# Experts with their one-hot products in one stretch, and a third layer whose first head starts from an unnormalised pair

**Profile.** The page is one execution under the profiler, slowest core; times in us unless marked ns, Lnnn a source line. Parts: engine busy times, 40 slices in busy tenths (PEclk is TensorE's granted clock), DMA queues, the critical chain, the costliest instruction groups (busy, mean ns, idle before and its releaser), DMA issues.

```text
span 2814.0 us, 30178 instructions
## 1 busy us (share of the span) xinstructions
PE 2651.1 (94%) x12176; PEld 1979.9 (70%) x12176; DVE 1516.8 (54%) x2830; ACT 1014.4 (36%) x1744; POOL 15.3 (1%) x20
## 2 busy tenths in 40 slices
PE   7989998889997999989999999889999999999998
PEld 6867677634445565668778888757778878778786
DVE  6257756457665498865354444656533233344534
ACT  5344445321113222224333233246643244432222
POOL 0000000000000000000000000000000000000000
PEclk9889999989998999999999999889999999999999
DMA  5411102399963210213212222122112423213120
GB/s 157 93 37 40 31 31 75 134 403 386 420 264 119 57 29 23 90 60 117 91 61 91 92 88 90 47 75 90 60 61 95 107 69 89 76 60 117 63 90 30
DMA packets 179968, 296.04 MB, mean 105 GB/s; under 512 B 26224, under 2 KB 122992, under 8 KB 171632
## 3 DMA queue, kind: packets, MB, share of 16 engines
q1 hardware_dynamic: 176304, 282.52, 28.9%
q0 software_dynamic: 2304, 8.39, 0.8%
q10 hardware_dynamic: 1216, 3.15, 0.3%
HBM read 288.79 MB, written 4.19 MB: 104 GB/s over the span
## 4 chain that ended last, share of the span: by engine, by line
PE 60%; DVE 6%; ACT 3%; issue 1%; DVEq 0%; ACTq 0%
PE ps L317 16%; PE ps L319 16%; PE ps L318 16%; PE ps L325 7%; PE ps L2017 2%; PE ps L331 1%; DVE ps L1942 1%; PE ps L340 1%; PE ps L2114 1%; PE ps L2044 0%; PE ps L384 0%; DVE x L2280 0%; DVE arena L2277 0%; DVE t L355 0%; ACT L2720 0%
## 5 line engine op out<-in xcount | busy, mean ns | idle before, releaser
L303 DVE TENSOR_TENSOR ws0l<-w,ws0h 128x1024 fp32r<-128x1024 f32 (+1 forms) x125 | 135.8, 1086 | 134.5 <-ACT ws0h L295 132.6
L303 DVE TENSOR_TENSOR ws1l<-w,ws1h 128x1024 fp32r<-128x1024 f32 (+2 forms) x125 | 134.8, 1079 | 131.5 <-ACT ws1h L295 131.5
L295 ACT ACTIVATE ws1h<-w 128x1024 fp32r<-128x1024 f32 (+2 forms) x125 | 117.3, 938 | 147.6 <-PE ps L319 142.0
L303 DVE TENSOR_TENSOR ws2l<-w,ws2h 128x1024 fp32r<-128x1024 f32 (+1 forms) x93 | 104.7, 1125 | 99.4 <-ACT ws2h L295 99.4
L295 ACT ACTIVATE ws0h<-w 128x1024 fp32r<-128x1024 f32 (+1 forms) x125 | 117.9, 943 | 103.7 <-PE ps L319 103.7
L1942 DVE SCALAR_TENSOR_TENSOR ps<-arena,ps 128x512 f32<-128x512 f32 x224 | 150.9, 748 | 0.0
L325 PE MATMUL ps<-arena 128*128 128x512 f32 (+11 forms) x440 | 134.7, 482 | 1.6 <-ACT t L762 1.1
L317 PE MATMUL ps<-hpc_hi,ws1h 128*128 128x512 f32 x320 | 128.0, 400 | 6.5 <-DVE ws1l L303 4.4
L317 PE MATMUL ps<-hpc_hi,ws2h 128*128 128x512 f32 x328 | 130.8, 399 | 1.5 <-issue 1.5
L318 PE MATMUL ps<-hpc_lo,ws2h 128*128 128x512 f32 x328 | 128.8, 393 | 0.0
L319 PE MATMUL ps<-hpc_hi,ws2l 128*128 128x512 f32 x328 | 128.7, 392 | 0.0
(11 more groups left out here) (565 smaller groups left out, 6184.1 us busy)
## 6 DMA issues: line engine op xcount, KB each, us to landing
w<-in_w_gate_up SPq DMA_DIRECT2D x32, 2048.0 KB, 11.6
w<-in_w_in SPq DMA_DIRECT2D x39, 1024.0 KB, 5.7
w<-in_w_down SPq DMA_DIRECT2D x32, 1024.0 KB, 12.5
w<-in_w_ff SPq DMA_DIRECT2D x16, 2048.0 KB, 8.3
w<-in_w_in SPq DMA_DIRECT2D x12, 2048.0 KB, 8.1
w<-in_w_in SPq DMA_DIRECT2D x48, 512.0 KB, 5.3
w<-in_w_branch SPq DMA_DIRECT2D x6, 2048.0 KB, 8.0
w<-in_w_out SPq DMA_DIRECT2D x4, 2048.0 KB, 8.0
```

Source lines behind the costliest of these rows:

```text
L295: A_(e).activation(pair_of(t)[0], tiles[t][1], ACT.Copy).then_inc(*e.inc(hi, ("hi", t)))
L303: e.go.tensor_tensor(p[1], tiles[t][1], p[0].bitcast(F32), ALU.subtract).then_inc(*e.inc(lo, ("lo", t)))
```

**Old kernel.**

| what | value |
|---|---|
| median of the runs | 2817.32 us (2815.51 to 2817.87) |
| profiled execution: own time / span | 2815.97 / 2814.0 us |
| TensorE busy over the span | 2651.1 us, 94% |
| VectorE busy over the span | 1516.8 us, 54% |
| ScalarE busy over the span | 1014.4 us, 36% |
| experts, 579 to 846 us: TensorE busy / granted clock / DMA share | 261.48 us / 0.98 / 0.89 |
| third layer, 1825.2 to 1835.9 us: TensorE busy / granted clock | 0.00 us / 0.50 |
| third layer, 1835.9 to 1847.3 us (gate products): TensorE busy / granted clock | 11.36 us / 0.81 |
| third layer, 1847.3 to 1858.2 us: TensorE busy / granted clock | 10.90 us / 1.00 |
| third layer, 1858.2 to 1863.0 us: TensorE busy / granted clock | 1.82 us / 1.00 |

**Reference program.**

```python
def hier_moe(h, w_group, b_group, w_expert, b_expert, w_gate_up, w_down):
...
    def run(args):
        xb, e = args
        gate, up = jnp.split(xb @ w_gate_up[e], 2, axis=-1)
        return (jax.nn.silu(gate) * up) @ w_down[e]

    y_buf = lax.map(run, (buf.reshape(n_blocks, MOE_BLOCK, d), blk_expert)).reshape(n_blocks * MOE_BLOCK, d)
    y = jax.ops.segment_sum(y_buf[dest] * w_s[:, None].astype(h.dtype), tok_s, num_segments=n_tok)
    return y.reshape(bsz, L, d)
...
def hybrid_layer(x, norm_g, w_in, conv_w, ml_bi, ml_bf, ml_norm_g, fox_bf,
                 pool_w, pool_scale, w_branch, w_out):
    B, S, _ = x.shape
    h = rmsnorm_3(x, norm_g)
    proj = jnp.einsum('bsd,dn->bsn', h, w_in)
    (aq, ak, av, ao, az, ai, af, bq, bk, bv, bz, bf, cu, cz, gates) = jnp.split(proj, SPLIT_POINTS_3, axis=-1)

    qk = jax.nn.silu(causal_depthwise_conv(jnp.concatenate([aq, ak], axis=-1), conv_w))
    aq, ak = jnp.split(qk, 2, axis=-1)
    hA = mlstm_chunkwise(aq.reshape(B, S, ML_HEADS, ML_HEAD_DIM),
                         ak.reshape(B, S, ML_HEADS, ML_HEAD_DIM),
                         av.reshape(B, S, ML_HEADS, ML_HEAD_DIM),
                         ai + ml_bi, af + ml_bf)
...
```

**Change tried.** In the experts all eight parts of the block before come after the gate and up products, in banks 0, 1, 3, 4, 5, 6, 7 and again 3; VectorE's additions follow the gating product `up`. In the third layer a second pair, x times the gain without the normalisation (`hpU`), is made while x gets its last addition; the sum of squares goes to bank 2, with the gate products of the part before between its parts; the six tiles of the first head use `hpU`, and the row of reciprocal roots, spread in the middle of the first tile and copied by ScalarE to `r9`, is multiplied in as VectorE takes the gates and the six tiles (`take0`). The normalised pair `hp3` is made in steps between them and is used from the second head on. The gate chain has one addition and two memsets less and works on negated rows. The first tap of the convolution moves from VectorE to ScalarE for all four heads, and the weights of the first head are requested before the gate's constants.

```diff
+        BACK = [ps[j] for j in (0, 1, 3, 4, 5, 6, 7, 3)]
...
-            def turn_x(bb):
+            def turn_x(bb, before):
                 e.wait_ge(*(in_xg if bb < NMAIN else in_xh)[bb % 2](("x", bb)))
                 for c in range(2):
+                    e.wait_ge(*dv(("xm", before, c)))
...
+                    e.wait_ge(*dv(("xm", bb - 1, 5 + c)))
...
             def back(bb, d):
 
-                n = 8 * bb + d
                 e.wait_ge(*dv(("onehot", bb)))
-                e.wait_ge(*dv(("y", bb, d // 4)))
-                e.wait_ge(*dv(("xm", (n - 3) // 8, (n - 3) % 8)))
-                products(e, ps[3 + n % 3][:], [(y_[:, P * d:P * d + P], onehot[bb % 2][:]) for y_ in (yo_hi, yo_lo)], ("cb", bb, d))
+                e.wait_ge(*dv(("y", bb, 0 if d < 4 else 1)))
+                e.wait_ge(*(dv(("xm", bb, 2)) if d == 7 else dv(("xm", bb - 1, 7))))
+                products(e, BACK[d][:], [(y_[:, P * d:P * d + P], onehot[bb % 2][:]) for y_ in (yo_hi, yo_lo)], ("cb", bb, d))
...
-                behind = {2: (0, 1, 2), 5: (3, 4, 5), 7: (6, 7)} if bb > b0 else {}
                 for k in range(8):
                     two_products(e, ps[2], xgT[bb % 2][:, k, :], [moe_w[2 * bb + r][0][1][:, k, :] for r in range(2)],
                                  k == 0, k == 7, ("gu", bb))
-                    for d in behind.get(k, ()):
+                if bb > b0:
+                    for d in range(8):
                         back(bb - 1, d)
...
-                old = range(8) if bb > b0 else ()
-                for d in old[0:3]:
-                    add(bb - 1, d)
                 if bb + 2 < b1:
                     place(e, bb + 2)
-                for d in old[3:6]:
-                    add(bb - 1, d)
                 up(bb)
-                for d in old[6:8]:
-                    add(bb - 1, d)
+                if bb > b0:
+                    for d in range(8):
+                        add(bb - 1, d)
...
-        n9 = Norm("n9", 8, D, tm[0], tm[1:3], roots[0], ps[6])
+        n9 = Norm("n9", 8, D, tm[0], tm[1:3], roots[0], ps[2])
+        r9 = tm[2]
...
-            for k in range(8):
-                e.wait_ge(*dv(("x8", k)))
-                pe_gram(e, n9, k, x[:, k, :])
-            pe_spread(e, n9)
...
             act_root(e, n8)
+            e.tile_end = tG + 1
+            act_hi(e, tG + 1)
+            for k in range(8):
+                e.wait_ge(*dv(("x8", k)))
+                e.go.activation(hpU[0][:, k, :], x[:, k, :], ACT.Copy, scale=vcol("norm_g_3", k)).then_inc(*e.inc(ev, ("hpU", k)))
...
             dve_fold(e, n8, 7)
-            add_norm(e, n8, yF, "norm_mlp_post_2", "x8")
+            def lowU(k):
+                e.wait_ge(*ev(("hpU", k)))
+                e.go.scalar_tensor_tensor(out=hpU[1][:, k, :], in0=x[:, k, :], scalar=vcol("norm_g_3", k),
+                                          in1=hpU[0][:, k, :].bitcast(F32), op0=ALU.mult, op1=ALU.subtract).then_inc(*e.inc(dv, ("hpU", k)))
+            add_norm(e, n8, yF, "norm_mlp_post_2", "x8", lowU)
+            e.tile_end = len(tiles) - 1
+            dve_lo(e, tG + 1)
             dve_diagonal(e, n9)
+            dve_lo(e, tG + 2)
             dve_recip(e, n9)
-            dve_row(e, n9)
...
+        hpU = (at("hpu_hi", 96 * KB, [P, 8, 512], F32R), at("hpu_lo", 112 * KB, [P, 8, 512], F32R))
...
         def gates_pe(e):
+
+            def rows(k):
+                e.wait_ge(*dv(("hpU", k)))
+                for j, (c0, m) in enumerate(((0, 4), (4, 12))):
+                    e.go.matmul(ps[j][0:m, :], gate_hi[:, k, c0:c0 + m], hpU[0][:, k, :], start=k == 0, stop=False)
+                    e.go.matmul(ps[j][0:m, :], gate_hi[:, k, c0:c0 + m], hpU[1][:, k, :], start=False, stop=False)
+                    i = e.go.matmul(ps[j][0:m, :], gate_lo[:, k, c0:c0 + m], hpU[0][:, k, :], start=False, stop=k == 7)
+                    if k == 7:
+                        i.then_inc(*e.inc(mm, ("tile", tG) if j else "ig"))
+
...
-            for j, (c0, m) in enumerate(((0, 4), (4, 12))):
-                for k in range(8):
-                    e.wait_ge(*dv(("hp3", k)))
-                    e.go.matmul(ps[j][0:m, :], gate_hi[:, k, c0:c0 + m], hp3[0][:, k, :], start=k == 0, stop=False)
-                    e.go.matmul(ps[j][0:m, :], gate_hi[:, k, c0:c0 + m], hp3[1][:, k, :], start=False, stop=False)
-                    i = e.go.matmul(ps[j][0:m, :], gate_lo[:, k, c0:c0 + m], hp3[0][:, k, :], start=False, stop=k == 7)
-                i.then_inc(*e.inc(mm, ("tile", tG) if j else "ig"))
+            for k in range(8):
+                e.wait_ge(*dv(("x8", k)))
+                pe_gram(e, n9, k, x[:, k, :])
+                if k:
+                    rows(k - 1)
+            rows(7)
...
-            norm_split_act(e, hp3, "hp3", tm[4:7])
+            e_ = tm[1]
+
+            def tap0(q):
+                e.wait_ge(*dv(("M", "ev", q, 0)))
+                e.go.activation(hb3[1][:, q, :], raws[q % 2][:, 0:512], ACT.Copy, scale=conv3[:, channel(0, q), 0:1]
+                                ).then_inc(*e.inc(ev, ("M", "tap0", q, 0)))
+
...
             act_hi(e, tG + 2)
-            e_ = tm[1]
+            e.wait_ge(*mm(("n9", "row")))
+            e.go.activation(r9[:], n9.bank[:], ACT.Copy).then_inc(*e.inc(ev, "r9"))
+            e.wait_ge(*in_g3("g3"))
             e.wait_ge(*dv("zf"))
             e.go.activation(e_[0:12, :], tm[0][0:12, :], ACT.Abs).then_inc(*e.inc(own_a))
             e.wait_ge(*e.last)
-            e.go.activation(e_[0:12, :], e_[0:12, :], ACT.Exp, scale=-1.0).then_inc(*e.inc(ev, "zexp"))
-            e.wait_ge(*dv("z1"))
-            e.go.activation(e_[0:12, :], e_[0:12, :], ACT.Ln).then_inc(*e.inc(ev, "zln"))
+            e.go.activation(e_[0:12, :], e_[0:12, :], ACT.Exp, scale=-1.0).then_inc(*e.inc(own_a))
+            act_hi(e, tG + 3)
+            e.wait_ge(*e.last)
+            e.go.activation(e_[0:12, :], e_[0:12, :], ACT.Ln, bias=1.0).then_inc(*e.inc(ev, "zln"))
+            tap0(0)
+            high(0)
+            act_hi(e, tG + 4)
+            tap0(1)
+            act_hi(e, tG + 5)
+            tap0(2)
             e.wait_ge(*dv("Am"))
             e.go.activation(ig[0:4, :], ig[0:4, :], ACT.Exp, scale=-1.0).then_inc(*e.inc(ev, "floor"))
+            act_hi(e, tG + 6)
+            tap0(3)
+            for k in range(1, 3):
+                high(k)
+            act_hi(e, tG + 7)
+            for q in range(4):
+                b = hb3[1][:, q, :]
+                e.wait_ge(*dv(("M", "cv", 0, q)))
+                e.go.activation(b, b, ACT.Silu).then_inc(*e.inc(ev, ("M", "silu", 0, q)))
+            for k in range(3, 8):
+                high(k)
+
+        def conv3_dve(e, hh, q):
+
+            r, o, ch = raws[q % 2], hb3[(hh + 1) % 2][:, q, :], channel(hh, q)
+            e.wait_ge(*ev(("M", "tap0", q, hh)))
+            for k in range(1, 4):
+                if k > 1:
+                    e.wait_ge(*e.last)
+                e.go.scalar_tensor_tensor(out=o, in0=r[:, k:k + 512], scalar=conv3[:, ch, k:k + 1], in1=o, op0=ALU.mult,
+                                          op1=ALU.add).then_inc(*e.inc(dv if k == 3 else own_v, ("M", "cv", hh, q) if k == 3 else None))
+
+        def take0(e, q):
+
+            e.wait_ge(*mm(("tile", ml_t[0][q])))
+            dst = tm[7][:]
+            if q < 4:
+                e.wait_ge(*dv(("M", "cv", 0, q - 2)))
+                dst = raws[q % 2][:, 3:515]
+            e.go.tensor_tensor(dst, SM.bank(q, 0)[:], r9[:], ALU.mult).then_inc(*e.inc(dv, ("M", "ev", q, 0)))
...
-            norm_split_dve(e, n9, "norm_g_3", hp3, "hp3", tm[4:7])
-            e.tile_end = len(tiles) - 1
-            dve_lo(e, tG + 2)
             g, z, e_ = e.go, tm[0], tm[1]
+
+            def norm(k0, k1):
+                for k in range(k0, k1 + 1):
+                    if k < k1:
+                        e.wait_ge(*dv(("hp3", k - 3)))
+                        g.scalar_tensor_tensor(out=tm[4 + k % 3][:], in0=x[:, k, :], scalar=vcol("norm_g_3", k), in1=r9[:], op0=ALU.mult,
+                                               op1=ALU.mult).then_inc(*e.inc(dv, ("hp3", "u", k)))
+                    if k > k0:
+                        e.wait_ge(*ev(("hp3", k - 1)))
+                        g.tensor_tensor(hp3[1][:, k - 1, :], tm[4 + (k - 1) % 3][:], hp3[0][:, k - 1, :].bitcast(F32), ALU.subtract
+                                        ).then_inc(*e.inc(dv, ("hp3", k - 1)))
+
             g.memset(raws[0][:, 0:3], 0.0).then_inc(*e.inc(own_v))
             g.memset(raws[1][:, 0:3], 0.0).then_inc(*e.inc(dv, "pad3"))
+            e.wait_ge(*ev("r9"))
             e.wait_ge(*in_g3("g3"))
-            e.wait_ge(*mm("ig"))
-            step(g.tensor_scalar(ig[0:4, :], ps[0][0:4, :], gb3[0:4, 0:1], None, ALU.add))
             e.wait_ge(*mm(("tile", tG)))
-            step(g.tensor_scalar(z[0:12, :], ps[1][0:12, :], gb3[0:12, 1:2], None, ALU.add), "zf")
-            e.wait_ge(*ev("zexp"))
```

(129 more changed lines are left out.)

**Estimate beforehand.** The prediction took both places as bound by TensorE: always busy in the experts, waiting in the third layer. Gains of 9 + 5 = 14 us from 2817.3 gave 2804 us, range 2797 to 2812.

**After the run.** The kernel now needs 0.85% less time.

| | before | after |
|---|---|---|
| median of the runs | 2817.32 us at the first measurement (3 runs), 2817.6 us of 4 runs beside the change | 2790.94 us (4 runs: 2790.58 to 2807.2) |
| ratio to before | 1 | 0.9915, 95% interval 0.9889 to 0.9942 |
| profiled execution: time / span | 2815.97 / 2814.0 us | 2791.26 / 2789.3 us |

The change is faster by about 26 us in the medians and 24.7 us in the two profiled executions, almost twice what was forecast (14 us), and outside the range (2797 to 2812 us). The page after: span, busy times with the number of instructions, and the granted clock in 40 slices.

A forecast was written before the change was run, and what follows sets the result against it.

The forecast's parts named there:

- the two places: The experts, where TensorE never rests, and the third layer, where it waits: 9 us and 5 us forecast.
- forecast 9 us: Experts: each of fifteen blocks loses two of three changes between expert and one-hot products, 0.6 us a block.
- 0.3 us for a way there and back: Experts: one change from expert products to one-hot products and back costs about 0.3 us.
- The strongest counter-case: DMA engines at 0.99 cannot feed shorter expert blocks, third layer's late pair cancels its gain: 2816 us; within 0.2% had 0.09.
- forecast 5 us: Third layer: net gain from an earlier first tile, less a wait before the second head and later-head costs.
- 15 us won at the first tile: Third layer: gate products run beside the sum of squares, so the first tile starts about 15 us earlier.
- 10 us given back before the second head: Third layer: VectorE and ScalarE work, including the whole normalised pair, shows as a wait of some 10 us.
- 1 us lost in the later heads: Third layer: a further ScalarE operation per tile in the later heads costs perhaps 1 us.
- the bill: Third layer: VectorE and ScalarE take gates, six tiles, convolution and normalised pair before the second head; some 10 us wait.

**Why the prediction was too small.**

**The direction and the two places were right, and both gains were put too low.** The kernel became 26 us faster, from 2817.3 to 2790.9 us, where 14 were forecast. Two causes make it up. In the experts each block of products lost two changes between matmuls on half of TensorE's array and matmuls on all of it, and went from 16.27 to 15.41 us. In the third layer the first head no longer waits for the normalised x, and its first weight tile starts 17.6 us earlier; 8.3 us come back as a wait for VectorE, and a lower clock behind it, before the second head. With the experts changed alone the kernel took 2804.4 us, with the third layer changed alone 2805.1 us.

**The experts, forecast 9 us, measured 14 us in the traces and 12.9 in the medians.** The main cause is the one that was named, the change between expert products and one-hot products, a seam. The rows show what differs across it: expert matmuls use half of TensorE's columns (128*64), one-hot matmuls all of them (128*128). The step that failed is the price: the forecast took 0.3 us for a way there and back and 0.6 us for the two that a block loses. Measured, a block became 0.86 us shorter. Two parts of this can be separated.

- The seam costs 0.37 us. With the one-hot products in two groups instead of one, in the same seven banks, a block took 15.78 us instead of 15.41. In the rows of that run its parts add up to about 0.35 us. The forecast read two rows: in the six one-hot matmuls (1.59 us instead of 6 x 0.23) it found the 0.2 us that are there, but it put the twelve expert matmuls ahead of them at 0.1 us too long, where 2.73 us instead of 6 x 0.43 is 0.15 us. Then it rounded the sum of 0.36 down to 0.3.
- The way from three groups to two is worth 16.27 - 15.78 = 0.49 us: one more seam, and about 0.12 us of waiting. The old third group, four matmuls, was not long enough to cover ScalarE's SiLU and VectorE's gating product. The turns behind it, matmuls that transpose the gated rows, wait for these: VectorE ended at 693.86 us and the turns started at 693.91. The four matmuls took 1.09 us up to the turns, of which 0.92 are their own step and 0.1 is seam, and the first two turns took 0.28 us instead of 0.22. Sixteen one-hot matmuls cover them. The forecast had no term for this.

The Trainium skill, "TensorEngine Tiling (Array Packing)", Key Properties, says that changing the tiling mode, not just the tile, drains TensorE; by that rule such a seam has a price, the trace agrees, and 0.37 us is its size here.

**A term that the forecast left out.** Behind the last block the eight parts of the one-hot products have no expert products to cover VectorE's additions. With three banks their sixteen matmuls began from 844.90 to 849.71 us, 4.81 us, with a wait of 0.42 us for an addition and longer steps behind it; with seven banks from 832.47 to 836.09, 3.62 us (3.62 us with two groups in seven banks too, so it is the banks). Together with a shorter wait behind them (9.5 to 9.1 us) this gave 1.6 us. Fifteen blocks gave 12.4 us: 15 x 0.86 = 12.9, less 0.4, most of it in two blocks in the middle in which TensorE waits for VectorE before and after.

**The strongest counter-case did not come.** It was that the DMA engines, at 0.99 of their time, could not feed shorter blocks. A block after the change moved 403 GB/s at a share of 0.97, before 392 at 0.99, and in neither kernel did an expert product wait for weights. A busy share near 1 in a stretch was no proof of a bound. That the five slots in each ring let the loads run late is a likely reason; no run shows it.

**The third layer, forecast 5 us, measured 11 us in the traces and 12 in the medians.** The forecast had 15 us won at the first tile, 10 us given back before the second head, and 1 us lost in the later heads; that is 4 us, and it wrote 5. The step that failed is the size of the first two, and a wait that it had read but gave no term.

- Won: from the first square of x to the first tile it was 38.8 us and became 21.2 us, 17.6 us. The six tiles with the row behind them then took 37.9 instead of 40.5 us, since the wait of 4.4 us for a weight pair behind the gate chain fell to 1.4 + 0.7 us; the forecast named this wait and did not add it. Together 20.2 us.
- Given back: behind the sixth tile TensorE needed 11.5 us until the second head's first tile, before 3.2 us. That is 8.3 us: a wait of 7.2 us, and about 1 us at the lower clock level behind it (0.63 granted in 4.2 us). 20.2 - 8.3 = 11.9 us.
- In the later heads, where the forecast had 1 us for the first tap on ScalarE, 0.9 us were lost: two waits of TensorE for VectorE's copies grew from 2.6 to 3.0 and from 2.2 to 2.6 us, and by as much in the execution with the third layer changed alone. That the tap on ScalarE is the reason was not tested. That leaves 11.0 us.

Which part does it: with the 48 gate products put behind the squares again the second head started 4.2 us later and the end came 4.3 us later, with the wait in front of the second head unchanged (7.3 us). So hiding the gate products under the additions to x gives about 4 us. In that run the first tile still came 25.7 us behind the first square, against 38.8 before. These 13.1 us are what the rest of the change brings there, above all that the first head no longer waits for the normalised pair: that wait was 10.8 us. No run put the normalised pair back by itself, and what is left of the 13.1 us was not taken apart.

What limits it now is VectorE. With 5.78 us more of work for VectorE ahead of the last five parts of the normalised pair, TensorE's wait grew from 7.2 to 11.9 us. With the gate chain run in one piece ahead of the tiles TensorE waited 6.0 us at the third tile, but only 4.1 us at the end, and 2.5 us were lost, about as much as VectorE's own waits grew (2.7 us). The forecast was right that VectorE and ScalarE get the bill. It put it at 10 us without a sum; measured it is 8.3 us, and VectorE was busy for 28.82 of 36.3 us under the six tiles.

**The 24.7 us of the two profiled executions.** The experts gave 14.0 us, the stage up to the third layer's squares lost 0.3, and from there to the end 10.9 us were won, which is the sum above (11.0). The granted clock differed in two places in between, and the two nearly cancel. In 20 us behind the last head's tiles it was 0.75 before and 0.89 after, which gave about 1.6 us. In the last merge both kernels wait the same 2.3 us for ScalarE, and behind it the clock was 1.00 before and 0.91 after over 20 us, which cost about as much.

**What to carry to other kernels.**

When matmuls that use half of the array alternate with matmuls that use all of it, count the changes between them: here each way there and back cost 0.37 us with no wait in sight, and the same work in one stretch also covered a wait for ScalarE and VectorE. A row scale can be taken after the products, so that the products start while the norm is still summed; what was on TensorE's path then becomes work for the engine that empties the banks, and the gain is the time moved less the wait at the next place that needs that engine. Where one engine's chain sets the end of a stretch, as VectorE's did here, a later start of that chain was lost in full (4.2 us), while a wait of another engine inside the stretch was mostly given back (6.0 us at the third tile, 2.5 us lost at the end): move each by itself and see.

**What the runs showed of the hardware.**

- The price of a change from full to half array and back was 0.37 us a block, spread over four steps that are each 0.05 to 0.1 us longer than their neighbours. It is shown neither as idle time nor as a wait of the matmuls; a busy time of 16.60 in 16.60 us hid it. Between the one-hot matmuls and the turns, which both use the whole array, there was no such step.
- The granted clock differed between executions in a stretch whose code is the same: 0.93 against 1.00 from 200 to 300 us, after which the experts began 7.3 us later. Executions of one kernel differed by up to some 20 us, so effects of 3 us were read from stretches of the traces.
- At the lower clock level, 1.2 GHz, the step of 512-column matmuls was 0.43 us (gate products at 1800.36 and 1800.79 us), at the higher level 0.23 us (1803.67 and 1803.90 us). The Trainium skill, "TensorE: Matmul & The Clock Gate", Wait — 56ns, not 53.3ns?, has 426.7 ns for 512 columns at 1.2 GHz; the trace agrees.
